# Two decoder layers on eight cores: first loads on one queue, a modulation behind the next exponential, layer 1's opening reordered

### What is the reference?

```python
mod = silu(c) @ w_ada + b_ada            # 6 groups of 1024: sh_a, sc_a, g_a, sh_f, sc_f, g_f
h = rmsnorm(x, g_attn) * (1 + sc_a) + sh_a
q, k, v, zu, zv = split(h @ w_in)        # 512, 128, 128, 512, 512 columns
q, k = rope(rmsnorm(q, g_q)), rope(rmsnorm(k, g_k))
a_out = window attention of 128 keys with a sink, 8 heads on 2 key heads
s_out = gelu(zu) * (causal 128x128 weights @ layernorm(gelu(zv)) + b_s)
x = x + g_a * (concat(a_out, s_out) @ w_out)
h = rmsnorm(x, g_ffn) * (1 + sc_f) + sh_f
x = x + g_f * (gated FFN of h with a causal convolution of width 3, 2816 wide)
```

### What does the change do?

The first three pieces of x and the constants (`small`) leave SyncE's queue. GpSimd issues small, x0, the eight w_ada, w_in_z, x1, w_in_u, w_in_q, x2, and then what it issued before. SyncE issues the tables after w_in_z has landed, not after the eighth w_ada, and x3 to x9 after x2 has landed. In `layer_flow` the fourth "h" step of a tile (its "xr" stays) goes behind the next block's first scores step. In layer 1 the heads of block 0 go between "zv" and the two "u".

```diff
     opening = norm(tiles[0]) + (norm(tiles[1]) if l == 1 else [])
     steps = gelus(tiles[0]) + (norm(tiles[1]) if l == 0 else [])
-    for B in blks[0:2]:
-        steps += [("qkv", B, 0), ("ss", B, 0), ("qn", B, 0), ("rope", B, 0)]
+    heads01 = [[("qkv", B, 0), ("ss", B, 0), ("qn", B, 0), ("rope", B, 0)] for B in blks[0:2]]
+    if l == 1:
+        steps = steps[:1] + heads01[0] + steps[1:] + heads01[1]
+    else:
+        steps += heads01[0] + heads01[1]
...
         steps += [("sc", B, 0)] if attn else []
         steps += [("mix", unmixed, 0)] if unmixed else []
-        unmixed = None
+        steps += unscaled
+        unmixed, unscaled = None, []
...
-            steps += xs[3] + [("wo", before, p) for p in h2]
+            steps += xs[3][:1] + [("wo", before, p) for p in h2]
+            unscaled = xs[3][1:]
...
+            def load_x(i):
+                src = I["xT"].rearrange("p (k n) -> p k n", k=8)
+                e.dma_start(out=XT[:, :, 256 * i:256 * i + 256], in_=src[:, :, 256 * i:256 * i + 256]).then_inc(*X_IN[i].up(0, 16))
+
+            e.dma_start(out=small[:], in_=I["small"][:, :]).then_inc(*C_IN.up(0, 16))
+            load_x(0)
             for j in range(NPRE):
...
-            for part in range(2):
-                load_win(0, part)
+            load_win(0, 0)
+            load_x(1)
+            load_win(0, 1)
             for half in range(2):
                 load_heads(0, half)
+            load_x(2)
...
             e.dma_start(out=cst, in_=I["cT"][:, :]).then_inc(*CT_IN.up(0, 16))
-            load_x(0)
-            e.dma_start(out=small[:], in_=I["small"][:, :]).then_inc(*C_IN.up(0, 16))
...
                 if l == 0:
-                    load_x(1)
-                    e.wait_ge(*WAF_IN[NPRE - 1].at(NPRE - 1))
+                    e.wait_ge(*WINZ_IN.at(0))
                     tables(0)
                     e.wait_ge(*PE_MOD.at(NPRE - 1))
                     spatial(0)
-                    e.wait_ge(*WINU_IN.at(0))
-                    load_x(2)
-                    e.wait_ge(*WINQ_IN.at(0))
+                    e.wait_ge(*X_IN[2].at(0))
                     for i in range(3, 10):
                         load_x(i)
```

### What does the profiler show before the change?

How to read it: one execution, slowest core, us unless ns; L and a number is a source line. 1 busy time by engine, 2 the same in 40 slices (tenths; PEclk the granted TensorE clock), 3 DMA queues, 4 the chain that set the end, 5 groups by cost and what they waited for, 6 DMA issues and landing times.

```text
span 1745.0 us, 32767 instructions; the slowest of 8 cores (1733.2 to 1745.0 us)
## 1 busy us (share of the span) xinstructions
PE 1584.3 (91%) x11572; PEld 1000.0 (57%) x11572; DVE 1122.5 (64%) x2227; ACT 985.2 (56%) x1792; POOL 704.6 (40%) x953
## 2 busy tenths in 40 slices
PE   1379899989999999999998899998999999999998
PEld 1146666655555555555554566665566666656665
DVE  0146666759973798469823666674898389738972
ACT  1357676656662567257714667665667256626750
POOL 2055666634440354024412566664344034404530
PEclk9679999989999999999999999998899999999999
DMA  9993442236754476538495022223476487638736
GB/s 166 193 245 68 73 74 50 30 70 101 136 102 79 81 127 102 90 58 138 77 180 102 14 37 38 38 25 74 88 137 110 83 161 130 112 67 164 128 71 131
DMA packets 61293, 172.23 MB, mean 99 GB/s; under 512 B 12992, under 2 KB 25792, under 8 KB 60112
## 3 DMA queue, kind: packets, MB, share of 16 engines
q0 software_dynamic: 43136, 142.86, 48.6%
q1 hardware_dynamic: 18000, 27.29, 5.4%
HBM read 301.47 MB, written 11.49 MB: 179 GB/s over the span
## 4 chain that ended last, share of the span: by engine, by line
PE 77%; DMA 8%; ACT 5%; DVE 4%; issue 4%; POOL 2%; ACTq 0%; DVEq 0%; POOLq 0%; SPq 0%
PE ps_ring L488 20%; PE ps_qkv L488 19%; PE ps_pv L747 17%; PE ps_scores L488 13%; PE ps_ring L689 5%; DMA sb_OV<-w_in_u 2%; DMA sb_XT<-xT 2%; DMA sb_OV<-w_ada 2%; DMA sb_OV<-w_ffn_out 1%; ACT sb_OV L851 1%; DVE sb_OV L1158 1%; PE ps_pv L488 1%; ACT sb_OV L918 1%; DVE sb_OV L1006 1%; PE ps_pv L641 1%
## 5 line engine op out<-in xcount | busy, mean ns | idle before, releaser
L1361 POOL TENSOR_TENSOR sb_OV<-sb_OV 128x368 bf16<-128x368 f32 (+2 forms) x264 | 260.7, 989 | 519.2 <-ACT sb_OV L881 436.0
L488 PE MATMUL ps_qkv<-sb_OV 128*128 128x370 bf16 (+4 forms) x2048 | 372.1, 337 | 16.4 <-DVE sb_OV L1095 13.9
L488 PE MATMUL ps_ring<-sb_OV 128*128 128x370 bf16 (+5 forms) x2312 | 371.8, 316 | 9.6 <-ACT sb_OV L807 5.3
L747 PE MATMUL ps_pv<-sb_OV 128*128 128x368 bf16 (+2 forms) x2112 | 346.8, 326 | 11.0 <-DVE sb_XT L1204 7.3
L488 PEld LDWEIGHTS ps_ring<-sb_OV 128*128 128x128 bf16 x2312 | 221.2, 98 | 145.7 <-issue 19.6
L488 PEld LDWEIGHTS ps_qkv<-sb_OV 128*128 128x128 bf16 x2048 | 203.6, 101 | 162.0 <-issue 40.3
L747 PEld LDWEIGHTS ps_pv<-sb_OV 128*128 128x128 bf16 x2112 | 207.6, 98 | 147.5 <-issue 17.6
L488 PE MATMUL ps_scores<-sb_OV 128*128 128x370 bf16 (+2 forms) x1408 | 241.5, 324 | 0.0
L488 PEld LDWEIGHTS ps_scores<-sb_OV 128*128 128x128 bf16 x1408 | 137.3, 98 | 89.6
L876 ACT ACTIVATE sb_OV<-ps_qkv,sb_small 128x368 f32<-128x368 f32 (+2 forms) x180 | 119.7, 666 | 104.6 <-PE ps_qkv L488 104.6
L876 ACT ACTIVATE sb_OV<-ps_ring,sb_small 128x368 f32<-128x368 f32 (+2 forms) x172 | 114.3, 667 | 105.9 <-PE ps_ring L488 105.9
(11 more groups left out here) (138 smaller groups left out, 1872.7 us busy)
## 6 DMA issues: line engine op xcount, KB each, us to landing
sb_OV<-w_ffn_in POOLq DMA_DIRECT2D x132, 512.0 KB, 6.2
sb_OV<-w_ffn_out POOLq DMA_DIRECT2D x48, 704.0 KB, 8.2
sb_OV<-w_ada POOLq DMA_DIRECT2D x48, 512.0 KB, 7.2
sb_XT<-xT SPq DMA_DIRECT2D x10, 1024.0 KB, 23.0
yT<-sb_XT SPq DMA_DIRECT2D x2, 2944.0 KB, 13.4
sb_OV<-w_out POOLq DMA_DIRECT2D x2, 2048.0 KB, 33.4
sb_OV<-w_in_q POOLq DMA_DIRECT2D x4, 768.0 KB, 35.3
sb_OV<-tables SPq DMA_DIRECT2D x2, 1152.0 KB, 26.1
```

What stands on the lines that cost most here:

```text
L488: ins = e.matmul(out, a, b, start=i == 0, stop=i == len(pairs) - 1)
L747: ins = e.matmul(PS[4 + u % 2][:, 0:B.OW], WD[n % NWD][:, f, :], actT[:, f, o:o + B.OW], start=f == 0, stop=f == NF - 1)
L1361: e.tensor_tensor(actT[:, f, o:o + B.OW], conv[0][i][:, 0:B.OW], conv[1][i][:, 0:B.OW], ALU.mult)._wait_ge(*ACT_SILU.at((A.n, v))).then_in ...
```

### What were the times without the change?

| what | before |
|---|---|
| median of 3 runs | 1747.12 us (1746.32 to 1749.58) |
| the profiled execution | 1746.86 us |
| its span on the slowest core, and on the others | 1745.0 us; 1733.2 to 1742.3 |
| mean granted TensorE clock of that core | 0.964 of full speed |
| TensorE busy | 1584.3 us (91%) |
| VectorE, ScalarE, GpSimd busy | 1122.5 us, 985.2 us, 704.6 us |
| TensorE idle at L689 for L953 | 13.2 us |
| moved by DMA | 172.23 MB, mean 99 GB/s |

### What did the forecast say?

TensorE bounds the kernel (77% of the chain), so time is to be had only where it stands still. 8.6 + 9.0 + 1.0 = 18.6 us off 1746.9 gives 1728.3, by the median 1728.5; range 1721 to 1741.

### What happened to the run time?

New time over old: 0.9869, so faster.

The changed kernel takes 1724.61 us, the kernel before 1746.72 (medians of four runs each on one chip), 22.1 us less; the ratio is 0.9869, with a 95% interval from 0.9849 to 0.9888. The forecast was 1728.5. Executions that ran at a lower clock on half or all of the cores are left out of every ratio and mean here, one of the four runs of the changed kernel (1983.6 us) among them, without which its median is 1724.35.

A forecast was written before the change was run, and what follows sets the result against it.

The forecast's parts named there:

- Part 1: First loads: moving small, x0, x1, x2 to GpSimd's queue cuts TensorE's waits in the opening; 8.6 us.
- x at 4.0: Opening loads: x pieces on GpSimd's queue cost 4.0 us per MB, with ends 3.4 and 4.6.
- The third block's projection: Opening: held by w_ada 8 and 9, it starts at 80.5 instead of 87.12, 6.6 us earlier.
- an addition of 2.1 us: Opening: x2 there in time, tile 2's squares no longer hold ScalarE up; 2.1 us more, 8.7 by 96.07.
- Rival (c): GpSimd's queue: x moves in 1,024 rows of 1 KB per piece, priced per packet; slower, 1778 us; chance 0.04.
- Part 2, layer 1: Tile ends in layer 1: moving the fourth modulation behind the next exponential saves 6.0 us over 7 waits.
- 0.85 of the 0.90 is won: Tile end: L689's 0.90 us wait for copy L953 goes, until VectorE's gate at its fifth matmul limits it.
- rival (b): Tile ends: L689 waits for a bank or VectorE's gate instead, 0.6 us each time; 1734.5 us; chance 0.13.
- Part 2, layer 0: Tile ends in layer 0: moving the fourth modulation saves 3.0 us, at 4 tiles.
- the four tiles: Layer 0's first four tiles: the 0.9 us won at each only lengthens TensorE's next wait for w_ada.
- Part 3: Layer 1's opening: first block's projection ahead of u starts the chain 1.65 us earlier; net 1.0 us.
- the exposed part of the added table load: Layer 1's opening: ScalarE's extra 1.28 us load to Ln, after the second block's copy, is exposed for 0.6 us.

The follow-up runs named there:

- e11: Kernel before with x1 alone moved to GpSimd's queue, between w_in_z and w_in_u; small, x0, x2 stay on SyncE's; ratio 1.0000.
- e10: Kernel before plus four extra 512-column matmuls filling TensorE's idle time ahead of L689, layer 1, tiles 1 to 6; ratio 0.9958.
- e2: Kernel before with only the fourth "h" step moved behind the next block's first scores, both layers; ratio 0.9935.
- e4: Kernel before with only the fourth "h" step moved behind the next block's first scores, layer 1 alone; ratio 0.9938.
- e6: Kernel before with fourth "h" step moved in both layers and one of eight row blocks of w_ada pieces 10 to 35 loaded; ratio 0.9831.
- e7: Changed kernel with GpSimd issuing w_ada loads of a tile's second block ahead of its layer-norm scaling; ratio 0.9822 to the kernel before.

### Why was the prediction right, and where it missed?

**Direction, place and range** were right: three parts faster, 1724.6 inside 1721 to 1741. The sum was 18.6, measured 22.1. That it came so near is in part luck: two terms were too small for the same reason, TensorE's clock, and one, part 2 in layer 0, gave nothing in the whole where 3.0 stood.

**Part 1.** Forecast 8.6, measured alone 8.9. Most steps are seen: w_ada complete at 36 (34.7 forecast), z at 44 (41.0), u at 55.9 (53.7), w_in_q at 68.7 (65.1), w_ada 9 at 81.3 (79.5), w_ada 11 at 102.7 (102.3), each later than forecast by 0.4 to 3.6 us; the weights cost 6.3 us per MB and not 6.0. x at 4.0 was right (3.9). The third block's projection started 5.4 us earlier (81.73), not 6.6, but took 4.0 instead of 5.28, so that it ended 6.7 earlier; the squares of tile 2 gave the other 2.0, and tile 1's group is 8.7 earlier, as forecast. The shorter projection stood in no term: the granted clock was 0.71 between 82 and 86 us, where before it was 0.50 between 87 and 92.5. That this made up for the later loads is luck. x2, which I had as an addition of 2.1 us, is a condition of more than that: e11, with x1 alone, gains nothing. Rival (c) falls with its premise and not with its price per packet: on q0 a piece of x doesn't go in 1,024 packets of 1 KB but in packets of some 4 KB, a quarter as many.

**Part 2, layer 1** is the term that was most off: 6.0 forecast, 9.8 measured in the mean of the cores and 8.4 in the stretch of the seven tiles. Its step "0.85 of the 0.90 is won" counted the wait and nothing behind it. The wait is gone, VectorE's gate costs 0.2 and not 0.05 (2.09 us for the group in place of 1.91), and not the 0.6 of rival (b), which falls. But I priced the idle time at its own length, while it also brought TensorE's clock down in some of the groups behind it. That is 2.8 us per core, and e10 shows 2.7 of it without taking the wait away. Seven waits of 0.9 and these 2.8, less seven times 0.2, are 7.7; 0.7 of the 8.4, and the 1.4 by which the mean of the cores is above the stretch, stay open.

**Part 2, layer 0**: 3.0 forecast, 2.7 alone and 4.3 by the stretches of e2 and e4, nothing beside part 1. The reason was right only in part. I took the four tiles at which w_ada absorbs the gain from the waits of core 0, and that core's 6.6 us stood for cores with 2.9 to 7.4. With part 2 the waits grow to 9.4 in the mean in e2 and 9.9 in the changed kernel (6.3 to 12.3), there at five to seven places and not at four tiles. e6 shows that what is hidden is 9.8 us and e7 that an earlier issue of the loads brings it back, 10.1 by the stretch and 8 by the ratios.

**Part 3**: 1.0 forecast (1.65 from the earlier start less 0.6), 2.5 measured and 2.1 by the stretches. The chain's own terms are right: from the end of the first projection to the start of the second it is the same length, so the 1.65 by which it starts earlier are kept, and between the second and the third projection the chain is 0.6 longer, the exposed part of the added table load that was forecast. On core 0 one sees it in the starts: 6.55 us between them (939.45 less 932.90) where it was 7.63, which is 1.68 less for the second projection (2.76 in place of 4.44) and 0.6 more for the load. The missing term is again the clock: in the mean of the cores the second projection is 0.9 us shorter than before, on all of them 2.76. 1.65, less 0.6, plus 0.9 is 1.95, which is the 2.1 of the stretches within their scatter; the last 0.5 of the 2.5 stay open.

The load to Ln takes 1.28 us and the Ln starts 0.01 us behind it, at 937.88. The Trainium skill ("ScalarE: Activation LUTs", What ACT_TABLE_LOAD costs) counts a drain of about 1.4 us with a switch, from which the prediction estimated that this part would lose 0.3. The drain is not seen here, and the run decides against it.

### What carries over to other kernels?

Price a gap on TensorE by what it does to the matmuls behind it, too: look in the windows view at the granted clock after each kind of gap before a wait is counted at its length. When one late load is moved up, follow the next one in the same queue or it takes the gain back. And read a wait on all cores before deciding that it absorbs something: what hides a gain on the core of the profile may be the next thing worth removing, here by issuing a load one step earlier.

### What did the runs show of the hardware?

Adding work made the kernel faster by 5.8 us: four matmuls of no use in a 0.90 us gap, at six tiles. Layer 1's tiles took 2.7 us less, and none of their groups of L689 was slow, where two per core had been. A projection behind 2.81 us of idle time was slow on half of the cores, one behind 1.02 us on none.

A load with rows of 1 KB cost 3.9 us per MB on GpSimd's queue, in packets of some 4 KB, and 3.4 to 4.6 on SyncE's, in packets of 1 KB. With both queues full they moved as many packets, 398 and 400 in 10 us, and with its small ones SyncE's got 18.9% of the engines' time. x1, 1 MB behind x0 and `small` on that queue, landed 65.5 us after its issue.
